# Three plain pairs instead of four in the feed-forward stage of a two-layer diffusion backbone, with weight low parts made by VectorE

## The edit

One plain pair a layer (the fourth row) becomes a unit, so a layer has three plain pairs and 19 units, and the combinations are made within three pairs. The low parts of the plain pairs' weights from the third tile on are subtracted by VectorE, at two places in each pair, and no longer by GpSimd. The order of VectorE's and ScalarE's work before and in the first unit is changed to fit. In the units, `first_half` of the unit before comes earlier where the slot order asks for it. In the first output tile of each chunk the products of the last hidden row come last, behind the low-part products of all other rows. The very last output tile is made half by half, and its first half is added into `x` and stored while the second half is still being made.

```diff
-PLAIN = 4
+PLAIN = 3
...
-                sp.wait_ge(acc_free[m % 2], 1 + acc_uses(DEPTH - 1, NT - KT + m) + 1)
-                sp.dma_start(out["x"][:, m, :], x[:, m, :]).then_inc(y_out, 16)
+            sp.wait_ge(last_x, 1)
+            sp.dma_start(out["x"][:, KT - 1, halves[0]], x[:, KT - 1, halves[0]]).then_inc(y_out, 16)
+            sp.wait_ge(acc_free[(KT - 1) % 2], 1 + acc_uses(DEPTH - 1, NT - 1) + 1)
+            sp.dma_start(out["x"][:, KT - 1, halves[1]], x[:, KT - 1, halves[1]]).then_inc(y_out, 16)
...
 # GpSimd
-                for t in range(T_FF + 2, T_FF + 2 * PLAIN):
-                    low(t)
...
 # ScalarE, plain pairs and first unit
                     if j + 1 < PLAIN:
                         high(g + 3)
-                    else:
-                        block_high(0, 1)
                     if j in (1, 2):
                         combo_high(("t1", "t2")[j - 1])
+                    if j == PLAIN - 1:
+                        block_high(0, 1)
...
-                    highs_after(-1)
+                    if c == 0:
+                        combo_high("b22")
+                    else:
+                        highs_after(-1)
...
-                        if c == 0 and b == 0:
-                            combo_high("b22")
...
 # VectorE, the last tile's update
+                        if last_one and half == 0:
+                            ins.then_inc(last_x, 1)
+                            dve.wait_ge(tile_done[p], 1 + slot_uses(l, t) + 1)
...
 # VectorE, plain pairs
                     dve.tensor_copy(shift_cols[:, 0, :], acc[0][:, 1, HALF:HALF + 2]).then_inc(acc_free[0], 1)
+                    if j + 1 < PLAIN:
+                        low(g + 2)
                     if j == 0:
                         for k in range(KT):
                             scaled_rows(k)
...
                     if j == 2:
                         combo_low("t1")
                         row_differences("t2")
-                    if j == 3:
                         combo_low("b21")
+                        weight_sum(0, 0, "S1")
                         combo_low("t2")
+                        sum_block_low(0, 0, "S1")
                         row_differences("t4")
-                        weight_sum(0, 0, "S1")
-                        sum_block_low(0, 0, "S1")
...
                     dve.tensor_copy(shift_cols[:, 1, :], acc[1][:, 1, HALF:HALF + 2]).then_inc(acc_free[1], 1)
+                    if j == PLAIN - 1:
+                        weight_sum(0, 0, "S2")
+                        combo_low("b22")
+                        sum_block_low(0, 0, "S2")
+                        weight_sum(0, 0, "S4")
...
-                    if j == PLAIN - 1:
-                        weight_sum(0, 0, "S2")
-                    else:
+                    if j < PLAIN - 1:
+                        low(g + 3)
                         plain_low_rows(j)
 # VectorE, units
...
+                        if c == 0 and i == 1:
+                            combo_low("t4")
...
+                        early = i and behind_s2 >= BLOCKS[c].index((i, "S2"))
+                        if early:
+                            first_half(c, i - 1)
...
 # TensorE
-                    out_products(range(3, n), "hi")
+                    out_products(range(3, n - 1), "hi")
                     pe.wait_ge(lo_made[0], 1 + slot_uses(l, start) + 1)
-                    out_products(range(n), "lo", last=True).then_inc(tile_done[0], 1)
+                    out_products(range(n - 1), "lo")
+                    out_products(range(n - 1, n), "hi")
+                    out_products(range(n - 1, n), "lo", last=True).then_inc(tile_done[0], 1)
...
+                        for half in range(2):
+                            for k in range(n):
+                                for w, y in ((w_hi, y_hi), (w_hi, y_lo), (w_lo, y_hi)):
+                                    mm = pe.matmul(acc[1][:, half, 0:HALF], w[1][:, k * P:(k + 1) * P], y[:, k, halves[half]],
+                                                   start=k == 0 and w is w_hi and y is y_hi, stop=k == n - 1 and w is w_lo)
+                            mm.then_inc((last_half, tile_done[1])[half], 1)
```

More of the change, by code:

```diff
@@ L169, in pair_loads @@
                     return seen
-ROWS_OUT = ((1, 1, 1, 1, 1, 1, 1, 0), (2, 1, 1, 1, 1, 1, 1, 0), (0,) * KT)
+ROWS_OUT = ((1, 1, 1, 1, 1, 1, 1, 0), (1, 1, 1, 1, 1, 1, 1, 0), (0,) * KT)
 def late_rows():
@@ L193, in late_rows @@
             for m in range(KT):
-                take((l, "out", c, m), (ROWS_OUT[c][m] if l == 0 else int(c == 0 and m < 5)))
+                take((l, "out", c, m), (ROWS_OUT[c][m] if l == 0 else int(c == 0 and m < KT + 1 - CHUNK_UNITS[0])))
     assert not rest
@@ L416, in build @@
                 rows_n.append(sb(f"rows_n{i}", [P, HALF_K, T], F32, first))
+                sb(f"y_rest{i}", [P, KT - PLAIN - HALF_K, T], F32, first)
         y_hi, y_lo = sb("y_hi", [P, KT, T], F32R), sb("y_lo", [P, KT, T], F32R)
@@ L493, in build @@
         hid_hi, hid_lo = sem("hid_hi"), sem("hid_lo")
+        last_half, last_x = sem("last_half"), sem("last_x")
         unit_in, unit_sums = [sem(f"unit_in{p}") for p in range(2)], sem("unit_sums")
@@ L726, in _ @@
                             load_mods("out", c, m + 1)
-            for m in range(KT):
+            for m in range(KT - 1):
                 sp.wait_ge(acc_free[m % 2], 1 + acc_uses(DEPTH - 1, NT - KT + m) + 1)
                 sp.dma_start(out["x"][:, m, :], x[:, m, :]).then_inc(y_out, 16)
+            sp.wait_ge(last_x, 1)
+            sp.dma_start(out["x"][:, KT - 1, halves[0]], x[:, KT - 1, halves[0]]).then_inc(y_out, 16)
+            sp.wait_ge(acc_free[(KT - 1) % 2], 1 + acc_uses(DEPTH - 1, NT - 1) + 1)
+            sp.dma_start(out["x"][:, KT - 1, halves[1]], x[:, KT - 1, halves[1]]).then_inc(y_out, 16)
             for s, n in ((k_out[0], 2), (k_out[1], 2), (v_out, 4), (s_out, 1)):
                 sp.wait_ge(s, 1 + 16 * DEPTH * n)
-            sp.wait_ge(y_out, 16 * KT)
+            sp.wait_ge(y_out, 16 * (KT + 1))
         @block.gpsimd
@@ L1590, in update @@
                     p = t % 2
-                    dve.wait_ge(tile_done[p], 1 + slot_uses(l, t) + 1)
+                    last_one = l == DEPTH - 1 and t == NT - 1
+                    if last_one:
+                        dve.wait_ge(last_half, 1)
+                    else:
+                        dve.wait_ge(tile_done[p], 1 + slot_uses(l, t) + 1)
                     dve.wait_ge(acc_free[p], 1 + acc_uses(l, t))
@@ L1788, in _ @@
                             take_c22(c, i - 1)
-                        sum_block_low(c, i, "S2")
-                        weight_sum(c, i, "S4")
+                        if c == 0 and i == 1:
+                            combo_low("t4")
+                        if c or i:
+                            sum_block_low(c, i, "S2")
+                            weight_sum(c, i, "S4")
                         if i:
                             second_half(c, i - 1)
-                        if c == i == 0:
-                            combo_low("b22")
                         late_mods("unit", FIRST_OF[c] + i)
+                        behind_s2 = slot_before(c, BLOCKS[c].index((i, "S4"))) or 0
+                        early = i and behind_s2 >= BLOCKS[c].index((i, "S2"))
+                        if early:
+                            first_half(c, i - 1)
                         sum_block_low(c, i, "S4")
                         weight_sum(c, i, "S3")
-                        if i:
+                        if i and not early:
                             first_half(c, i - 1)
@@ L1811, in _ @@
                         take_c12(c, i)
-                        if c == i == 0:
-                            combo_low("t4")
                     last = CHUNK_UNITS[c] - 1
@@ L2331, in _ @@
                     unit_block(c, len(BLOCKS[c]) - 1)
-                    out_products(range(3, n), "hi")
+                    out_products(range(3, n - 1), "hi")
                     pe.wait_ge(lo_made[0], 1 + slot_uses(l, start) + 1)
-                    out_products(range(n), "lo", last=True).then_inc(tile_done[0], 1)
+                    out_products(range(n - 1), "lo")
+                    out_products(range(n - 1, n), "hi")
+                    out_products(range(n - 1, n), "lo", last=True).then_inc(tile_done[0], 1)
                     ready(start + 1)
                     gemm_by_part(1, h(y_hi), h(y_lo), slot_uses(l, start + 1), n)
-                    stage(start + 2, KT - 2, y_hi, y_lo, n)
+                    if l == DEPTH - 1 and c == len(FF_CHUNKS) - 1:
+                        stage(start + 2, KT - 4, y_hi, y_lo, n)
+                        ready(start + KT - 2)
+                        gemm_by_part(0, h(y_hi), h(y_lo), slot_uses(l, start + KT - 2), n)
+                        ready(start + KT - 1)
+                        for half in range(2):
[4 more added lines that the diff above has]
```

(3 more changed lines are left out.)

## What the kernel has to compute

```
# two layers; 512 latent and 128 context tokens, D_MODEL = 1024, D_FF = 2816; all in float32
def trunk_layer(x, cond, lw, ...):
    mods = silu(cond) @ w_ada + b_ada          # shift1, scale1, gate1, shift2, scale2, gate2
    h = rms_norm(x, norm1_gain) * (1 + scale1) + shift1
    # h @ w_in feeds three mixers: pooling, neighbourhood attention, gated linear attention
    x = x + gate1 * (concat(y_pool, y_na, y_la) @ w_out)
    h2 = rms_norm(x, norm2_gain) * (1 + scale2) + shift2
    x = x + gate2 * swiglu(h2, w_ffn_in, w_ffn_out)
    return x, ...

def swiglu(h, w_ffn_in, w_ffn_out):
    hg, hu = split(h @ w_ffn_in, 2, axis=-1)
    return (silu(hg) * hu) @ w_ffn_out
```

## Where the time went without the edit

| | |
|---|---|
| time, median of 3 runs | 1588.3 us (1586.92 to 1589.47) |
| profiled execution: its own time, span | 1588.84 us, 1587.1 us |
| TensorE matmul busy | 1517.6 us, 96% of the span |
| VectorE busy | 1139.5 us, 72% |
| ScalarE busy | 725.8 us, 46% |
| GpSimd busy | 378.3 us, 24% |
| mean granted TensorE clock | 0.993 of full speed |
| chain that ended last | TensorE 77%, VectorE 12%, ScalarE 6% |

### Profiler output for the unedited kernel

One profiled execution on the slowest core, in us unless ns is written; L12 is line 12 of the kernel. 1 busy time (PEld: TensorE's weight loads), 2 busy tenths in 40 slices (PEclk: granted clock), 3 DMA queues, 4 the chain that ended last, 5 costly groups with the idle time before them and its releaser, 6 DMA issues.

```text
span 1587.1 us, 30221 instructions
## 1 busy us (share of the span) xinstructions
PE 1517.6 (96%) x11944; PEld 1444.2 (91%) x11944; DVE 1139.5 (72%) x2150; ACT 725.8 (46%) x1475; POOL 378.3 (24%) x210
## 2 busy tenths in 40 slices
PE   4989999899999999999999999999998999999999
PEld 3878988799989999999988788989998999999998
DVE  3674887868896887888678668796888666625641
ACT  4393565546352254145446645644455315523540
POOL 0000000054224333422440000003532343333332
PEclk9899999999999999999999999999999999999999
DMA  9235422122224234433232352212231422221222
GB/s 349 98 141 202 150 79 85 42 66 67 93 110 167 85 130 148 148 132 120 74 123 67 122 186 89 74 54 67 67 114 60 168 83 70 88 96 54 80 85 101
DMA packets 55900, 171.95 MB, mean 108 GB/s; under 512 B 6496, under 2 KB 15968, under 8 KB 55520
## 3 DMA queue, kind: packets, MB, share of 16 engines
q1 hardware_dynamic: 55776, 170.27, 30.8%
HBM read 166.44 MB, written 3.80 MB: 107 GB/s over the span
## 4 chain that ended last, share of the span: by engine, by line
PE 77%; DVE 12%; ACT 6%; issue 2%; DMA 2%; POOL 1%; SPq 0%; DVEq 0%; ACTq 0%; PEldq 0%
PE acc L1925 29%; PE acc L1908 10%; PE acc L2304 10%; PE bank_S L2304 7%; PE bank_P L2304 7%; PE acc L1890 3%; PE acc L2324 1%; PE banks_OX L2109 1%; PE banks_OX L2175 1%; PE bank_S L2077 1%; DMA w_gm<-in_w_ada 1%; PE bank_P L2094 1%; DVE w_lo L1689 1%; ACT w_hi L831 1%; PE bank_P L1847 1%
## 5 line engine op out<-in xcount | busy, mean ns | idle before, releaser
L751 POOL TENSOR_TENSOR w_lo<-w_raw,w_hi 128x1024 fp32r<-128x1024 f32 (+1 forms) x77 | 203.1, 2637 | 866.7 <-ACT w_hi L831 866.7
L831 ACT ACTIVATE w_hi<-w_raw 128x1024 fp32r<-128x1024 f32 (+2 forms) x121 | 122.9, 1016 | 333.9 <-PE acc L1925 236.6
L1925 PE MATMUL acc<-y_hi,w_hi 128*128 128x320 f32 x808 | 183.8, 308 | 0.0
L1925 PE MATMUL acc<-y_lo,w_hi 128*128 128x320 f32 x808 | 183.8, 308 | 0.0
L1595 DVE SCALAR_TENSOR_TENSOR x<-acc,mods,x 128x320 f32<-128x320 f32 (+2 forms) x192 | 72.6, 434 | 151.8 <-PE acc L1925 119.1
L1908 PE MATMUL acc<-h_hi,w_hi 128*128 128x322 f32 (+1 forms) x512 | 164.7, 322 | 2.2 <-DVE w_lo L1300 1.9
L1908 PE MATMUL acc<-h_lo,w_hi 128*128 128x322 f32 (+1 forms) x512 | 161.2, 315 | 0.5 <-PE bank_P L1847 0.5
L1908 PE MATMUL acc<-h_hi,w_lo 128*128 128x322 f32 (+1 forms) x512 | 160.5, 314 | 0.0
L1040 ACT ACTIVATE w_hi<-acc 128x512 fp32r<-128x512 f32 x144 | 86.0, 597 | 152.0 <-DVE acc L1681 78.9
L1689 DVE TENSOR_TENSOR w_lo<-acc,w_hi 128x512 fp32r<-128x512 f32 x144 | 99.3, 690 | 57.9 <-ACT w_hi L1040 56.6
L1925 PEld LDWEIGHTS acc<-y_hi,w_hi 128*128 128x128 f32 x808 | 135.0, 188 | 0.0
(11 more groups left out here) (345 smaller groups left out, 4004.5 us busy)
## 6 DMA issues: line engine op xcount, KB each, us to landing
w_raw<-in_w SPq DMA_DIRECT2D x86, 512.0 KB, 3.6
w_gm<-in_w_ada SPq DMA_DIRECT2D x40, 512.0 KB, 5.5
w_unit<-in_wu SPq DMA_DIRECT2D x40, 512.0 KB, 4.4
mod_w<-in_w_ada SPq DMA_DIRECT2D x40, 512.0 KB, 5.2
w_raw<-in_wu SPq DMA_DIRECT2D x32, 512.0 KB, 4.4
w_raw<-in_w SPq DMA_DIRECT2D x32, 448.0 KB, 3.3
bias<-in_bias SPq DMA_DIRECT2D x24, 384.0 KB, 4.1
w_ada<-in_w_ada SPq DMA_DIRECT2D x16, 512.0 KB, 13.5
```

What stands on the lines that cost most here:

```text
L751: pool.tensor_tensor(w_lo[p][:, 0:n], raw[p][:, 0:n], w_hi[p][:, 0:n].bitcast(F32), ALU.subtract).then_inc(lo_made[p], 1)
L831: act.activation(w_hi[p][:, 0:n], raw[p][:, 0:n], ACT.Copy).then_inc(hi_made[p], 1)
L1925: mm = pe.matmul(acc[p][:, half, 0:m.shape[-1]], w[:, k * P:(k + 1) * P], m, start=w is w_hi[p] and k == 0 and part is hi, stop=w is w_lo[ ...
```

## Measured

The kernel now needs 0.74% less time.

The kernel after takes 1575.72 us (median of 4 runs, 1574.10 to 1577.84) against 1587.61 us (median of 4, 1585.55 to 1589.47): 11.9 us less, ratio 0.9926, 95% interval 0.9908 to 0.9945 (8.7 to 14.6 us less). 1580.3 us was predicted, with a range of 1577 to 1584.8 us.

The account below looks back on a forecast made before the run. The prediction took TensorE's matmul issue, one every 0.146 us, to bound the feed-forward stage; its terms, 3.5 + 4.2 + 0.7 - 0.4 = 8.0 us less, gave 1580.3 us, range 1577 to 1584.8 us.

Parts of the forecast that it names:

- the chunk ends: At the six feed-forward chunk ends, the 4.5 us wait for the last hidden row all but vanishes: about 4.2 us less.
- the fourth pair: In each layer's feed-forward stage, one plain pair becomes a unit: 12 matmuls fewer, 24 in all, 3.5 us less.
- the last tile: At the program's end, the first half is added and stored while TensorE makes the second: 0.7 us less.
- The charge for later high parts of the first tiles: At the first plain tiles, whose high part comes later: perhaps 0.4 us a layer more; the sum subtracts 0.4 us.
- The waits at the first unit: TensorE's waits at each layer's first unit: about 4 us a layer, much like before the change.
- The packed work before the first unit: Between a tile's end and the second accumulator's release: about 11 us of VectorE against 8.8 us of TensorE work.
- VectorE's low parts for GpSimd's quiet: Feed-forward stage: four added VectorE subtractions a layer, 1.3 us each, offset by operations no longer stretched beside GpSimd: even.
- The rival of the prediction: VectorE's operations stay stretched though GpSimd is quiet: some 6 us more a layer before the first unit, 1592 us; slower 0.04.

## Looking back

### Why the time fell by half as much again as predicted

The direction was right, but the sum, 8.0 us, was too small: 11.9 us were measured, and 1575.72 us lie below the stated range of 1577 to 1584.8 us. By the traces the chunk ends gave 1.9 us more than predicted, the fourth pair 1.4 us more and the last tile 0.1 us more, 11.4 us in all; the last 0.5 us are not located and lie within the interval of the times (8.7 to 14.6 us).

**The main cause is the order at the chunk ends, 6.1 us of the 11.9 us, and it was the term mis-sized.** Each feed-forward chunk ends with a first output tile that needs the last hidden row, and TensorE stood waiting for it. The profile listed these six waits with 4.5 us in all (0.43 us at the chunks of 8, 0.91 us at those of 7), and the prediction took 4.2 us. With the last row's products moved to the end of the tile, and nothing else of the change, the kernel took 1582.41 us in place of 1588.76 us, and by the trace TensorE needed 6.1 us less at the six ends. The step that failed is that the listed idle time was taken for the price of a wait. It counts from the modelled end of a matmul, 0.31 us after its start, while the next could have started after 0.147 us: each wait is worth 0.16 us more than listed, and the matmuls right behind it lost another 0.1 us. At a chunk of 7 the listed 0.91 us were 1.18 us. What was right is that the wait vanishes and doesn't move: twelve or fourteen more matmuls stand ahead of the row's products, 1.8 us or more. The Trainium skill, "Perfetto Trace Analysis", section "Tensor Engine Instruction (MATMUL, LD_WEIGHTS)", says that TensorE's end in a trace is an estimate, not a measurement. The trace is in line with it, with matmuls of 0.31 us that start 0.147 us apart. The true ends no run here shows.

**The fourth pair made into a unit: 3.5 us less 0.4 us predicted, 4.5 us found.** Twelve matmuls fewer a layer at 0.146 us were right: the profile counts 24 fewer, 3.5 us. The charge for later high parts of the first tiles did not come: the plain pairs' tiles run without an idle wait. (It was put at 0.4 us a layer, and the sum took 0.4 us for both layers; with 0.8 us it would have been 7.6 us.) The waits at the first unit were taken as much like now, and in the balance they were. Before, five waits there cost TensorE about 5.5 us a layer by its starts; after, one wait of 2.9 us and matmuls at half pace behind it, 1.5 us more, together 4.4 us. But the wait at the last unit of the first chunk grew by 0.75 us and the added unit lost 0.3 us, as every later unit does. From the first unit to the first output product TensorE lost 7.8 us a layer before (55.3 us for 324 matmuls at 0.1466 us) and 7.8 us after (67.6 us for 408). The 1.0 us beyond the 3.5 us lies elsewhere: 0.6 us in the first output tile of the chunk of 8, where a short stop ahead of the last unit's block is gone, and about 0.3 us in the plain tiles, since a pair's 96 matmuls took 14.24 us and not 14.07 us. Which part of the new order ended that stop was not shown. With the three pairs, VectorE's low parts and the new order, but the chunk ends and the last tile as before, the kernel took 1584.65 us against 1588.76 us, 4.1 us less, and its trace showed 4.5 us less.

**The packed work before the first unit: right in size, in part by luck.** The prediction put 11 us of VectorE between a tile's end and the release of the second accumulator, where TensorE has 8.8 us of work. It was 11.4 us, and TensorE waited 2.7 us. But two tiles' evictions lie in it and not one, and 1.1 us of it is a pair of low parts stretched beside a GpSimd subtraction (2.67 us, where an undisturbed pair took 1.55 us), for GpSimd was not wholly quiet. That this one wait is not what bounds the first unit was shown by moving 1.55 us of VectorE's work behind the release: the wait fell to 1.3 us and the stretch up to the first output product stayed at 67.6 us.

**VectorE's low parts for GpSimd's quiet: even, as predicted.** With the low parts back on GpSimd the kernel took 1575.02 us, against 1575.72 us for the kernel after. The rival of the prediction, operations that stay stretched and 1592 us, did not come. VectorE's operations with two operands in SBUF do stretch beside GpSimd (0.82 to 2.50 us), but it makes no difference to the time, since VectorE waits for TensorE before the last pair either way (1.91 us, and 0.89 us with GpSimd subtracting). The Trainium skill, "GPSIMD Engine Reference", section "1. Specifications", has the SBUF interfaces shared with VectorE, with contention for VectorE instructions with two SBUF inputs; the trace agrees, for the one operation with an operand in PSUM kept its 0.81 us beside a running subtraction.

**The last tile by halves: 0.8 us by the trace, 0.7 us predicted.** The update behind the last matmul went from 1.14 to 0.68 us, and what follows it, the store, from 2.66 to 2.28 us. This part was not run alone.

The earlier `first_half` in the units was not tried by itself either: it is part of the 4.5 us.

### What to carry to other kernels

Where a stream of matmuls is pipelined, price a wait by the starts on both sides, next start less last start less the pace, with what the matmuls right behind it lose, and not by the idle time listed: here each cost 0.27 us more than it showed (0.91 us cost 1.18 us, 0.43 us cost 0.70 us). Order the products of a tile by when their inputs come, the latest last, before looking for larger savings; here six waits under a microsecond were worth more than a pair of tiles replaced by a cheaper scheme in each layer. And a wait that ends on the chain of an engine without gaps can just move when one operation of that chain is put behind it, as it did here.

### What the runs showed of the hardware

A TensorE that had run densely and then stood for 2.7 us came back at the lower of its two levels (1.2 and 2.4 GHz), in both layers of each of the three kernels that have this wait (the kernel after, the same with the chunk ends and the last tile as before, and the same with the low parts on GpSimd). In layer 0 of the kernel after the granted clock was 0.52 in the 3.3 us behind the wait, and most of twelve matmuls started 0.267 us apart in place of 0.147 us; in layer 1 it fell 0.4 us after the first matmul behind the wait. Then the full clock came back. Behind waits of 1.2 to 1.3 us (the kernel before, and the kernel with the differences for `t4` later) the granted clock stayed at 1.00. Waits of 2.05 to 2.13 us in the mixers went either way: in the kernel after the lower clock followed the one at 287 us and not the same one of layer 1, at 1049 us.
